# Exchanging the rotary halves by small on-chip transfers instead of a matrix product

### What does this kernel compute?

```python
ROT_DIM = HEAD_DIM // 4          # 16 of 64
def partial_rope(t, cos, sin):
    tf = t.astype(jnp.float32)
    half = ROT_DIM // 2
    x1, x2, rest = tf[..., :half], tf[..., half:ROT_DIM], tf[..., ROT_DIM:]
    c, s = cos[None, :, None, :], sin[None, :, None, :]
    out = jnp.concatenate([x1 * c - x2 * s, x2 * c + x1 * s, rest], axis=-1)
    return out.astype(t.dtype)
...
    q = partial_rope(q.reshape(b, s, N_HEADS, HEAD_DIM), cos, sin)
    k = partial_rope(k.reshape(b, s, N_KV_HEADS, HEAD_DIM), cos, sin)
    v = v.reshape(b, s, N_KV_HEADS, HEAD_DIM)
    y_attn = band_attention(q, k, v, attn_sink[l]) @ w_attn_proj[l]
```

### What does the change do?

Two transfers of 8 rows for each head (four for a tile), issued by ScalarE, copy the halves of raw into each other's place in a second tile, whose other rows stay zero (GpSimd clears it once a layer). VectorE multiplies that with the sine, whose sign is put in once per kernel from the row sums of the rotation matrix. Raw, its cosine product and the exchanged tile each have two slots. VectorE takes the turned part of a query later in its order, the second key's raw product earlier, and ScalarE splits a query's weights at step 3 instead of step 0.

```diff
+def rope_slot(name):
+
+    return name[2] % 2
...
+        self.raw = [self.tmp[0], self.TG[:, 0:S]]
+        self.cosine = [self.tmp[1], self.TG[:, S:2 * S]]
+        self.swap = [self.PB[:, 0:S], self.PB[:, S:2 * S]]
...
-    def rotate(*name):
-        take_misc("rot", *name)
-        e.wait_ge(*c.at("rope_raw", *name))
-        e.matmul(m.misc[:, :], m.AUX[:, AUX1["rot"]:AUX1["rot"] + P], m.tmp[0], start=True, stop=True).then_inc(
-            *c.up("rotated", ("rotated", *name)))
-
     def turn_v(l, t):
         take_misc("vt", l, t)
         e.wait_ge(*c.at("v_raw", l, t))
@@ -526,13 +530,11 @@
     def qkv(l):
         ready = h_ready("mix", l)
         three_chunks(*(chunk(name, m.HH, m.HL, ready=ready) for name in (("k", l, 0), ("k", l, 1), ("v", l, 0))), 2 * l)
-        e.wait_ge(*c.at("loaded", "aux1"))
-        later(lambda: rotate("k", l, 0), lambda: rotate("k", l, 1), lambda: turn_v(l, 0))
+        later(lambda: None, lambda: None, lambda: turn_v(l, 0))
         whole(chunk(("v", l, 1), m.HH, m.HL))
         later(lambda: turn_v(l, 1))
         for j in range(KT):
             whole(chunk(("q", l, j), m.HH, m.HL))
-            later(lambda j=j: rotate("q", l, j))
         late()
...
+    def exchange(*name):
+
+        slot, half = rope_slot(name), 8
+        if name[0] == "k":
+            e.wait_ge(*c.at("swap_zero", name[1]))
+        e.wait_ge(*c.at("rope_raw", *name))
+        for h in range(2):
+            for x in range(2):
+                to, of = 64 * h + half * x, 64 * h + half * (1 - x)
+                e.dma_start(m.swap[slot][to:to + half, :], m.raw[slot][of:of + half, :]).then_inc(
+                    *c.up(f"exchanged{slot}", *([("exchanged", *name)] if h and x else []), by=16))
+
     def qkv(l):
         if l == 0:
             for k in range(KT):
@@ -936,9 +950,13 @@
         split_hi(first + 3)
         rx(2 * l)
         split_hi(first + 4)
+        exchange("k", l, 0)
+        exchange("k", l, 1)
         whole(chunk(("v", l, 1)))
         for j in range(KT):
-            whole(chunk(("q", l, j)))
+            whole(chunk(("q", l, j), split_at=3))
+            later(lambda j=j: exchange("q", l, j))
+        late()
...
+    def signed_sine():
+
+        sine = m.AUX[:, AUX1["sin"]:AUX1["sin"] + S]
+        e.tensor_reduce(m.ST[:, 0:1], m.AUX[:, AUX1["rot"]:AUX1["rot"] + P], AX.X, ALU.add).then_inc(*c.up("rope", ("rot_sign",)))
+        e.wait_ge(*c.at("rot_sign"))
+        e.tensor_scalar(sine, sine, m.ST[:, 0:1], -1.0, ALU.mult, ALU.mult).then_inc(*c.up("rope", ("sine",)))
+        e.wait_ge(*c.at("sine"))
+
     def rope_raw(dst, *name):
 
-        scale = -(64 ** -0.5) if name[0] == "k" else 1.0
-        e.scalar_tensor_tensor(m.tmp[0], bank_of(*name), scale, m.RX, ALU.mult, ALU.mult).then_inc(
+        scale, slot = -(64 ** -0.5) if name[0] == "k" else 1.0, rope_slot(name)
+        e.scalar_tensor_tensor(m.raw[slot], bank_of(*name), scale, m.RX, ALU.mult, ALU.mult).then_inc(
             *c.up("rope", ("rope_raw", *name), ("acc_free", *name)))
         e.wait_ge(*c.at("rope_raw", *name))
-        e.tensor_tensor(m.tmp[1], m.tmp[0], m.AUX[:, 0:S], ALU.mult).then_inc(*c.up("rope", ("rope_cos", *name)))
+        e.tensor_tensor(m.cosine[slot], m.raw[slot], m.AUX[:, 0:S], ALU.mult).then_inc(*c.up("rope", ("rope_cos", *name)))
 
     def rope_turned(dst, *name):
-        e.wait_ge(*c.at("rotated", *name))
-        e.tensor_tensor(m.tmp[2], m.misc[:, :], m.AUX[:, S:2 * S], ALU.mult).then_inc(
-            *c.up("rope", ("misc_free", "rot", *name)))
-        e.wait_ge(*c.at("misc_free", "rot", *name))
-        e.tensor_tensor(dst, m.tmp[1], m.tmp[2], ALU.add).then_inc(*c.up("rope", ("roped", *name)))
+        slot = rope_slot(name)
+        if name[0] == "k" and name[2]:
+            e.wait_ge(*c.at("roped", "k", name[1], 0))
+        e.wait_ge(*c.at("exchanged", *name))
+        e.tensor_tensor(m.tmp[2], m.swap[slot], m.AUX[:, S:2 * S], ALU.mult).then_inc(*c.up("rope", ("rope_sin", *name)))
+        e.wait_ge(*c.at("rope_sin", *name))
+        e.tensor_tensor(dst, m.cosine[slot], m.tmp[2], ALU.add).then_inc(*c.up("rope", ("roped", *name)))
...
+        if l == 0:
+            signed_sine()
         e.wait_ge(*c.at("rx", 2 * l))
         e.wait_ge(*c.at("done", first))
         k_at = lambda t: m.KK[:, t, :]
         rope_raw(k_at(0), "k", l, 0)
         split_lo(first + 4)
+        e.wait_ge(*c.at("done", N["k", l, 1]))
+        rope_raw(k_at(1), "k", l, 1)
         e.wait_ge(*c.at("done", N["v", l, 0]))
         v_raw(l, 0)
-
-        def keys():
-            rope_turned(k_at(0), "k", l, 0)
-            rope_raw(k_at(1), "k", l, 1)
-        later(keys, lambda: rope_turned(k_at(1), "k", l, 1), lambda: v_turned(l, 0))
+        later(lambda: rope_turned(k_at(0), "k", l, 0), lambda: rope_turned(k_at(1), "k", l, 1), lambda: v_turned(l, 0))
         whole(chunk(("v", l, 1), lambda: v_raw(l, 1)))
         later(lambda: v_turned(l, 1))
         for j in range(KT):
             whole(chunk(("q", l, j), lambda j=j: rope_raw(m.ZQ[:, j, :], "q", l, j)))
-            later(lambda j=j: rope_turned(m.ZQ[:, j, :], "q", l, j))
+            later(lambda: None, lambda j=j: rope_turned(m.ZQ[:, j, :], "q", l, j))
+        late()
         late()
...
+        if l:
+            e.wait_ge(*c.at("done", N["down", l - 1, KT - 1, 2]))
+        for x in range(2):
+            e.memset(m.swap[x], 0.0).then_inc(*c.up("swap_zero", *([("swap_zero", l)] if x else [])))
```

### Where does the old version spend its time?

One profiled execution on the slowest core, in us unless ns is written; L12 is line 12 of the kernel. 1 busy time (PEld: TensorE's weight loads), 2 busy tenths in 40 slices (PEclk: granted clock), 3 DMA queues, 4 the chain that ended last, 5 costly groups with the idle time before them and its releaser, 6 DMA issues. The chain is left out here.

```text
span 2606.1 us, 29111 instructions
## 1 busy us (share of the span) xinstructions
PE 2496.9 (96%) x11057; PEld 1911.0 (73%) x11057; DVE 1389.4 (53%) x2469; ACT 926.5 (36%) x1583; POOL 164.3 (6%) x127
## 2 busy tenths in 40 slices
PE   8999999999999999999998999998888988799999
PEld 6666788868888776667887788886555555588887
DVE  4666555455544466665554555445654464655532
ACT  3344322342222223443223322323555453433321
POOL 0010000101110000100001111100000000100000
PEclk9999999999999999999999999999899898899999
DMA  4222233323334322122333233343212120233332
GB/s 145 66 65 59 80 117 118 111 77 120 121 113 134 125 65 73 58 65 88 117 120 97 90 120 121 105 138 113 69 49 70 38 62 22 90 97 97 97 112 91
DMA packets 68362, 242.15 MB, mean 93 GB/s; under 512 B 7638, under 2 KB 8918, under 8 KB 68224
## 3 DMA queue, kind: packets, MB, share of 16 engines
q1 hardware_dynamic: 66240, 234.44, 28.7%
q0 software_dynamic: 832, 3.75, 0.4%
q10 hardware_dynamic: 1152, 2.10, 0.2%
HBM read 238.12 MB, written 2.13 MB: 92 GB/s over the span
## 5 line engine op out<-in xcount | busy, mean ns | idle before, releaser
L476 PE MATMUL bank<-HH,WH 128*128 128x512 f32 x2088 | 874.2, 419 | 32.6 <-DVE HL L1393 24.6
L478 PE MATMUL bank<-HH,WL 128*128 128x512 f32 x2088 | 823.6, 394 | 0.0
L477 PE MATMUL bank<-HL,WH 128*128 128x512 f32 x2088 | 822.8, 394 | 0.0
L1367 DVE TENSOR_TENSOR WL<-WR,WH 128x1024 fp32r<-128x1024 f32 (+2 forms) x401 | 493.1, 1230 | 380.2 <-ACT WH L887 380.0
L887 ACT ACTIVATE WH<-WR 128x1024 fp32r<-128x1024 f32 (+2 forms) x401 | 415.7, 1037 | 647.1 <-PE bank L478 555.4
L476 PEld LDWEIGHTS bank<-HH,WH 128*128 128x128 f32 x2088 | 397.4, 190 | 175.0 <-issue 98.5
L477 PEld LDWEIGHTS bank<-HL,WH 128*128 128x128 f32 x2088 | 398.3, 191 | 90.0 <-issue 17.0
L478 PEld LDWEIGHTS bank<-HH,WL 128*128 128x128 f32 x2088 | 396.9, 190 | 85.7
L476 PE MATMUL bank<-FH,WH 128*128 128x512 f32 x528 | 206.6, 391 | 0.0
L478 PE MATMUL bank<-FH,WL 128*128 128x512 f32 x528 | 205.7, 390 | 0.0
L477 PE MATMUL bank<-FL,WH 128*128 128x512 f32 x528 | 205.5, 389 | 0.0
(11 more groups left out here) (288 smaller groups left out, 2754.8 us busy)
## 6 DMA issues: line engine op xcount, KB each, us to landing
WR<-in_weights SPq DMA_DIRECT2D x433, 512.0 KB, 3.6
WR<-in_weights SPq DMA_DIRECT2D x8, 384.0 KB, 3.1
xT<-in_x SPq DMA_DIRECT2D x8, 256.0 KB, 6.7
out_x<-xT ACTq DMA_DIRECT2D x8, 256.0 KB, 3.8
WINN<-bias_vectors POOLq DMA_DIRECT2D x1, 1824.0 KB, 7.3
STRIP<-bias_vectors POOLq DMA_DIRECT2D x1, 1024.0 KB, 8.7
WR<-in_weights SPq DMA_DIRECT2D x8, 128.0 KB, 2.4
AUX<-in_aux SPq DMA_DIRECT2D x1, 768.0 KB, 9.1
```

Of the source, the lines that this page charges most:

```text
L476: e.matmul(bank, hi, hi_x[:, k0 + k, :], start=first and k == ks[0], stop=False)
L477: e.matmul(bank, hi, lo_x[:, k0 + k, :], start=False, stop=False)
L478: mm = e.matmul(bank, lo, hi_x[:, k0 + k, :], start=False, stop=last and k == ks[-1])
L1367: e.tensor_tensor(m.WL[:, r, k0:k1, :], m.WR[:, r, k0:k1, :], m.WH[:, s, k0:k1, :].bitcast(F32), ALU.subtract).then_inc(*c.up("split_lo", ...
```

### How fast was the old version?

| what | value |
| --- | --- |
| time, median of 3 runs | 2606.05 us (2604.07 to 2607.99) |
| the profiled execution: its time, its span | 2607.89 us, 2606.1 us |
| TensorE busy with products | 2496.9 us, 96% of the span |
| VectorE busy | 1389.4 us, 53% |
| ScalarE busy | 926.5 us, 36% |
| granted TensorE clock, whole span | 0.978 |
| stage of layer 0, 31 to 97 us: TensorE, VectorE, ScalarE busy | 64.25, 41.60, 12.12 us, clock 1.00 |
| stage of layer 1, 940 to 1001 us: the same | 59.04, 36.38, 9.93 us, clock 1.00 |
| one weight split, high part on ScalarE, low part on VectorE | 1037 ns, 1230 ns |

### Faster or slower?

Run time went up by 0.8%.

The changed kernel takes 2627.53 us (median of 4 runs, 2624.11 to 2627.99) against 2606.61 us for the kernel before: 20.9 us more, a ratio of 1.008 (95% interval 1.0065 to 1.0095). It is slower; 2597 us was predicted.

A forecast was written before the change was run, and what follows sets the result against it. The prediction took TensorE to bound the two query-key-value stages and the gain to reach the end: 21.6 us gross, less 7.4 at the last queries and 5 at the keys, leaves 9.2, so 2606.05 becomes about 2597 us, range 2588 to 2603.

The forecast's parts named there:

- The gain: Query-key-value stages on TensorE: 20 rotations at 0.87 us go, 17.4 us, plus some 4 us of waits; gross 21.6 us.
- the overlap: Two query-key-value stages: TensorE busy in almost every slice, VectorE and ScalarE working ahead; no loss counted for queries before the last.
- The landing behind the last query: After each layer's last query: last transfer lands near 98.0, second score product near 100.5, not 98.68; 7.4 us off the gain.
- The keys and values: At the keys, ScalarE issues eight transfers before splitting weights, delaying VectorE; TensorE waits 2.5 us per layer, 5 us in all.
- The rival that the prediction named: Both places, both layers: transfers queue behind the 512 KB load, landing 10 us after issue; TensorE idles 30 us, about 2615; slower 0.10.

### Why was the prediction wrong?

**The main cause.** It forecast 2597 us, 9 us faster, and the time is 2627.5 us, 20.9 us slower, because of a ring of waits between VectorE and ScalarE that is slower than TensorE. The change replaced 20 rotation products on TensorE by four small transfers for each tile, issued by ScalarE. Issued in a row, each holds ScalarE for 0.65 us, so four take 2.6 us, in ScalarE's order ahead of the weight split; VectorE waits for that split, then does the turned part, and only then the next query's raw product, for which the next four issues wait. A turn takes 6.99 us and a query on TensorE 5.45 us. VectorE falls back with every query, and TensorE waits 11.6 us at the second score product of each layer, 20.0 and 19.0 us in the two stages of queries, keys and values, where the kernel before waited 1.9 us in each. These 35.2 us more, less 17.4 us for the rotations, and some 3.6 us of slow products make 21.4 us; the medians are 20.9 us apart. (The two profiled executions are 16.2 us apart, mostly because that of the kernel before had two more slow stretches of 2 us each.) With the ring opened (the split ahead of the issues and the turned part behind the next raw product, transfers unchanged) a query took 5.44 us, and the kernel 2604.8 us, 22.7 us less. That is still only the time of the kernel before (ratio 0.9995, 0.9985 to 1.0004). Its profile shows what stands against the 20 rotations: waits of 5.0 us at the scores of each layer, 3.0 and 5.4 us at the values, and slow products behind them.

**The gain was right.** The prediction put the 20 rotation products at 17.4 us and the waits for them at 4 us, 21.6 us together. Without any exchange, the turned part left out, the kernel took 2586.4 us, 20.4 us under the kernel before.

**The step that failed** is the overlap. The prediction started from VectorE and ScalarE working ahead of TensorE, looked at the transfers only behind the last query and at the keys, and so put the queries between at nothing. The two engines had slack in busy time (ScalarE was busy 12.12 of 66 us), but not in order: a turn through both took 6.99 us against 5.45. The issues' own time on ScalarE was never put into a sum, and busy time does not count it. That it is the number of issues: two for each tile instead of four gave 5.68 us for a query and 2599.0 us; all four with one row each in place of eight gave 2625.5 us. That it is also where they stand: issued by SyncE they gave 6.04 us and 2606.4 us.

**The landing behind the last query.** It was estimated at 3.0 us after the raw product, from a 2.4 us load of 128 KB; it was 4.0 us, 2.0 of them the three issues that stand ahead of the last. The second score product was forecast 5.5 us behind the end of the raw product; in the kernel with the ring opened it started 6.5 us behind it, after a wait of 5.0 us. The term was mis-sized by 1 us for each layer.

**The keys and values.** A wait of 2.5 us per layer was forecast; it was 4.2 and 3.4 us. The mechanism is in the main the forecast one, the split behind the issues: with SyncE issuing the waits fell to 2.1 and 1.2 us.

**The clock was left out.** Behind the wait of 4.2 us in layer 0 and behind both of 11.6 us the granted clock was at 0.5 for a while, and products were 0.43 us apart instead of 0.23: 1.6 us lost near 48 us, and 6 us at half clock behind the first scores. Those 6 us cost only 1.2: a later mark of the layer (GpSimd clears the tile QS at 297.43 before, 309.28 after) is 11.9 us late where the second score was 10.7 us late. The rest fell on work that VectorE paces anyway; that reason is argued, not tested. A wait is no sure sign of it: the 3.4 us one of layer 1 was followed by the full clock, and a 1.6 us one that both kernels have was followed by slow products in the kernel before alone.

**The rival that the prediction named,** small transfers queued behind a weight load and landing 10 us late, did not happen: behind the last query of each layer they could be used 4.0 us after the first issue, and an eighth of the bytes changed 2 us at most. It had given a time near 2615 us, nearer to the truth for a wrong reason. Where ScalarE split the weights first, one landing in layer 0 did come 1.7 us late; why was not looked into. The Trainium skill, "DMA: Bandwidth & Descriptors", section "Issuing engines are not separate DMA queues", says that what the issuing engine spends on starting a transfer is usually small beside the transfer. Here it was not: 2.6 us of issuing in 4.0 us from first issue to landing. The measurement decides.

### What carries over to other kernels?

When a product on the busiest engine is replaced by transfers, follow one round through every engine's order, with the issues in it as time of the engine that issues them, and compare the longest ring with the pace of the bound. Busy shares of the other engines say nothing about a ring that runs through all of them. Put what waits for a transfer behind the work that starts the next one, and issue as few transfers as will do: here their number counted and their bytes hardly did. Where the change makes TensorE wait, allow for slow products after the wait.

### What was not expected of the hardware?

An 8-row transfer on the chip, 16 KB, held its issuing engine 0.63 us (median), on ScalarE and on SyncE alike; a weight load of 512 KB with 128 rows held SyncE 0.33 us (median). With one row instead of eight the median was 0.61 us. A 1.6 us wait of TensorE, the same in both kernels, was followed by 1.2 GHz products in one profiled execution and by the full clock in the other. Whether the difference to the load comes of the partitions, or of both ends lying on the chip, was not tried. ScalarE began its next activation (62.94) only 0.11 us after the fourth issue.
